# Layer norm totals on VectorE, two sets of token sums, no filler products, and the first two panels behind a norm side by side

## What was changed

GpSimd's part of the layer norms goes. VectorE adds up the tiles and the squares in the stream of its residual adds, and TensorE makes one set of sums of each of the two totals, two sets in place of five. The filler products leave the layer norms. In the RMS norm `r0` VectorE adds the seventh square to the total, so two sets of sums are made and not three. The first two panels behind a norm (of q and k, or gate and value) are computed side by side: the first half of both, with a weight unit each, tile by tile, then the second half of one and of the other; a step waits for the high or the low part alone. The weight units are stored in that order.

```diff
@@ -72,6 +72,9 @@
             for k0 in range(0, k // P, 2):
                 out.append((name, layer, k0, 2, c, 512))
 
+    def side_by_side(at):
+        out[at + 1], out[at + 2] = out[at + 2], out[at + 1]
+
     def ffn(layer):
         for c in range(0, D_FF, 256):
             fm("ffn_w_up", layer, D, c, c + 256)
@@ -88,7 +91,9 @@
     ffn(1)
     for l in range(2):
         rq, rv, rg, mqk, mv, mo, ga, gb = 0, 1024, 2048, 3072, 4096, 5120, 6152, 7176
+        beside_norm = len(out)
         fm("w_in_2", l, D, rq, rq + 1024)
+        side_by_side(beside_norm)
         tm("w_in_2", l, D, rv, rv + 1024)
         fm("w_in_2", l, D, mqk, mqk + 1024)
         tm("w_in_2", l, D, mv, mv + 1024)
@@ -341,8 +348,8 @@
         return u
 
     def gemm_fm(st, tiles, k_tiles, hi, lo, ready, evacuated, tile0=0, beside=None, after_panel=None,
-                in_third=None, split_end=False):
-        for panel in range(tiles // 2):
+                in_third=None, split_end=False, first=0):
+        for panel in range(first, tiles // 2):
             banks = [2 * (at["turn"] % 2), 2 * (at["turn"] % 2) + 1]
             at["turn"] += 1
             f0 = tile0 + 2 * panel
@@ -382,6 +389,38 @@
             if after_panel and panel == 0:
                 after_panel()
 
+    def gemm_two_panels(ready, panels):
+
+        banks = []
+        for _ in panels:
+            banks.append([2 * (at["turn"] % 2), 2 * (at["turn"] % 2) + 1])
+            at["turn"] += 1
+
+        def products(p, u, k, kt):
+            wh, wl = (t[u % HL][:, :].rearrange("p (k c) -> p k c", k=4) for t in (m.w_hi, m.w_lo))
+            for step, (wt, a) in enumerate(((wh, m.h_hi), (wh, m.h_lo), (wl, m.h_hi))):
+                w.wait_ge(*after(ready[step % 2], (ready[2], kt)))
+                for j, b in enumerate(banks[p]):
+                    if kt == 0 and step == 0:
+                        bank_is_free(b)
+                    mm = e.matmul(bank[b][:, :], wt[:, k, j * P:(j + 1) * P], a[:, kt, :],
+                                  start=kt == 0 and step == 0, stop=kt == DT - 1 and step == 2)
+            return mm
+
+        units = [unit_is_split(), unit_is_split()]
+        for k in range(4):
+            for p, u in enumerate(units):
+                mm = products(p, u, k, k)
+                if k == 3:
+                    mm.then_inc(*mark("gemm", ("unit", u)))
+        for p, (st, f0, evacuated) in enumerate(panels):
+            u = unit_is_split()
+            for k in range(4):
+                mm = products(p, u, k, 4 + k)
+            mm.then_inc(*mark("gemm", ("unit", u), ("tile", st, f0), ("tile", st, f0 + 1)))
+            for j, b in enumerate(banks[p]):
+                freed[b] = evacuated(f0 + j)
+
     def gemm_tm(st, hi, lo, ready, evacuated, beside):
         for panel in range(2):
             for kt0 in range(0, DT, 2):
@@ -423,10 +462,10 @@
                           start=first and tb == 0, stop=last, skip_group_check=True)
         mm.then_inc(*mark("sumsq", *keys))
 
-    def token_sums(b, tile, first, last):
+    def token_sums(b, tile):
         for tb in range(TB):
             mm = e.matmul(bank[b][:, tb:tb + 1], tile[:, tb * P:(tb + 1) * P], m.ones[:, 0:1],
-                          start=first and tb == 0, stop=last, skip_group_check=True)
+                          start=tb == 0, stop=True, skip_group_check=True)
         return mm
 
     def flush_squares(st):
@@ -563,6 +602,9 @@
         ready = ("h_hi", "h_lo", st)
         for panel in range(FT // 2):
             first = conv and panel == 0
+            if not conv and panel == 0:
+                gemm_two_panels(ready, [("g" + tag, 0, lambda f: ("gate_act", (tag, f))), ("v" + tag, 0, lambda f: ("value_in", (tag, f)))])
+                continue
             gemm_fm("g" + tag, 2, DT, m.h_hi, m.h_lo, ready, lambda f: ("gate_in" if conv else "gate_act", (tag, f)), 2 * panel,
                     beside=(lambda: flush_squares(st)) if first else None,
                     after_panel=(lambda: spread_for_products(st)) if first else None)
@@ -571,7 +613,7 @@
                 in_third=None if conv else lambda: centre("r" + str(int(tag) - 1), "dn" + tag), split_end=tag != "0")
 
     def centre(st, gemm):
-        w.wait_ge(*after("tally", (gemm, 3)))
+        w.wait_ge(*after("x_tally", (gemm, 3)))
         bank_is_free(SUM)
         e.matmul(bank[SUM][:, :], m.ones[:, :], m.tally[:, :], start=True, stop=True).then_inc(*mark("x_sum", st))
         freed[SUM] = ("centre", st)
@@ -580,37 +622,32 @@
         rest = attention(st)
         gemm_fm(st + "o", DT, DT, m.o_hi[st], m.o_lo[st], ("o_hi", "o_lo", st), lambda f: ("x_new", (st + "o", f)), beside=rest)
         ffn(str(layer), f"f{layer}", True)
-    flush_squares("r0")
+    w.wait_ge(*after("six_added", "r0"))
+    bank_is_free(SUMSQ)
+    sum_square(m.tally, True, False, ("r0", "tally"))
+    w.wait_ge(*after("squared", ("r0", 7)))
+    sum_square(m.scr[5], False, True, ("r0", 7))
+    freed[SUMSQ] = ("root", "r0")
     keep_clock(3)
     spread_inverse("r0")
     freed[SPREAD] = ("x_normed", ("r0", DT - 1))
     keep_clock(6)
 
     def layer_norm(st, gemm, clock_after):
-        w.wait_ge(*after("sq_pool", (st, 5)))
+        w.wait_ge(*after("x_tally", (gemm, 7)))
+        bank_is_free(SPREAD)
+        token_sums(SPREAD, m.tally).then_inc(*mark("sumsq", (st, "sum")))
+        w.wait_ge(*after("sq_sum", (st, 7)))
         bank_is_free(SUMSQ)
-        token_sums(SUMSQ, m.scr[0], True, False)
-        w.wait_ge(*after("tally", (gemm, 6)))
-        bank_is_free(SPREAD)
-        token_sums(SPREAD, m.tally, True, False)
-        w.wait_ge(*after("centred_sq", (st, 6)))
-        token_sums(SUMSQ, m.scr[1], False, False)
-        w.wait_ge(*after("x_new", (gemm, 7)))
-        token_sums(SPREAD, m.x[:, 7, :], False, True).then_inc(*mark("sumsq", (st, "sum")))
-        keep_clock(1)
-        w.wait_ge(*after("centred_sq", (st, 7)))
-        token_sums(SUMSQ, m.scr[2], False, True).then_inc(*mark("sumsq", (st, "squares")))
+        token_sums(SUMSQ, m.scr[0]).then_inc(*mark("sumsq", (st, "squares")))
         freed[SUMSQ] = ("var", st)
         freed[SPREAD] = ("mean_sq", st)
         w.wait_ge(*after("mean", st))
         bank_is_free(SUM)
         spread_columns(SUM, 212).then_inc(*mark("mean_row", st))
         freed[SUM] = ("recentred", (st, DT - 1))
-        keep_clock(2)
         spread_inverse(st)
         freed[SPREAD] = ("x_normed", (st, DT - 1))
-        if clock_after:
-            keep_clock(6)
 
     for layer in range(DEPTH):
         L = str(layer)
@@ -677,7 +714,8 @@
                 for _ in coming:
                     pass
 
-        gemm_fm("qk" + L, DT, DT, m.h_hi, m.h_lo, ready, lambda f: ("rope_copy", (L, f)))
+        gemm_two_panels(ready, [("qk" + L, f0, lambda f: ("rope_copy", (L, f))) for f0 in (0, 2)])
+        gemm_fm("qk" + L, DT, DT, m.h_hi, m.h_lo, ready, lambda f: ("rope_copy", (L, f)), first=2)
         gemm_tm("rv" + L, m.h_hi, m.h_lo, ready, lambda panel, t: ("v_act" if t % 2 else "v_dve", (L, panel, t)), begin("r"))
         finish("r")
 
@@ -966,7 +1004,7 @@
             centred_square(f, f)
         for f in (6, 7):
             w.wait_ge(*after("x_new", (gemm, f)))
-            w.wait_ge(*after("sq_pool", (st, f - 5)))
+            w.wait_ge(*after("sq_sum", (st, f - 5)))
             centred_square(f, f - 5)
         w.wait_ge(*after("sumsq", (st, "sum")))
         e.activation(stats[:, 212:216], bank[SPREAD][:, 0:TB], ACT.Copy, scale=-1.0 / D).then_inc(*mark("mean", st))
@@ -1177,6 +1215,10 @@
             for f, b in tiles:
                 w.wait_ge(*after("gemm", ("tile", gemm, f)))
                 e.tensor_tensor(m.x[:, f, :], m.x[:, f, :], bank[b][:, :], ALU.add).then_inc(*mark("x_new", (gemm, f)))
+                if st == "r0" and f == 6:
+                    w.wait_ge(*after("squared", (st, 6)))
+                    w.wait_ge(*after("tally", (st, ON_POOL - 1)))
+                    e.tensor_tensor(m.tally[:, :], m.tally[:, :], scr[4][:, :], ALU.add).then_inc(*mark("six_added", st))
             if gain:
                 for f, _ in tiles:
                     low_part(st, f, gain)
@@ -1191,7 +1233,26 @@
                 e.scalar_tensor_tensor(m.x[:, f, :], m.x[:, f, :], ALPHA, m.r_bc[:, :],
                                        ALU.mult, ALU.add).then_inc(*mark("prepared", (st, f)))
 
+        def add_x(f, first=False):
+            w.wait_ge(*after("x_new", (gemm, f)))
+            if first:
+                if f == 5:
+                    w.wait_ge(*after("x_sum", st))
+            else:
+                w.wait_ge(*after("x_tally", (gemm, f - 1)))
+            e.tensor_tensor(m.tally[:, :], m.x[:, f - 1, :] if first else m.tally[:, :], m.x[:, f, :],
+                            ALU.add).then_inc(*mark("x_tally", (gemm, f)))
+
+        def add_square(f, s):
+            w.wait_ge(*after("centred_sq", (st, f)))
+            if f > 1:
```

(25 more changed lines are left out.)

## The computation

```python
def _layer_norm(x, g, b):
    xf = x.astype(jnp.float32)
    mu = xf.mean(-1, keepdims=True)
    var = jnp.square(xf - mu).mean(-1, keepdims=True)
    return ((xf - mu) * lax.rsqrt(var + NORM_EPS_2) * g.astype(jnp.float32) + b.astype(jnp.float32)).astype(x.dtype)
...
for l in range(DEPTH):
    proj = x @ w_in[l]
    ...
    mix = (gate_a * y_ret + gate_b * y_ml) @ w_out[l]
    x = _layer_norm(DEEPNORM_ALPHA * x + mix, ln1_g[l], ln1_b[l])
    gu = x @ w_gate_up[l]
    hidden = jax.nn.silu(gu[..., :D_FF_2]) * gu[..., D_FF_2:]
    x = _layer_norm(DEEPNORM_ALPHA * x + hidden @ w_down[l], ln2_g[l], ln2_b[l])
```

## Baseline

| what | before |
|---|---|
| time, median of 3 runs | 3202.93 us (3202.74 to 3203.75) |
| profiled execution: its own time | 3203.11 us |
| its span | 3201.3 us |
| TensorE busy | 3135.0 us (98%) |
| VectorE, ScalarE, GpSimd busy | 1551.0, 1118.1, 114.1 us |
| product of 128x512 in the panels (L370) | 390 to 392 ns each, overlapping: 24 in a row take 5.5 us |
| fillers (L416) | 39 products, 14.6 us |
| column sums (L428) | 160 products of 128x1 in four norms, 25.3 us |
| VectorE add of 128x512 in a norm (L1468) | 0.60 us on the chain |

### One profiled run, no edit

One profiled execution on the slowest core, in us unless ns is written; L12 is line 12 of the kernel. 1 busy time (PEld: TensorE's weight loads), 2 busy tenths in 40 slices (PEclk: granted clock), 3 DMA queues, 4 the chain that ended last, 5 costly groups with the idle time before them and its releaser, 6 DMA issues.

```text
span 3201.3 us, 35270 instructions
## 1 busy us (share of the span) xinstructions
PE 3135.0 (98%) x14047; PEld 2522.9 (79%) x14047; DVE 1551.0 (48%) x2271; ACT 1118.1 (35%) x1728; POOL 114.1 (4%) x85
## 2 busy tenths in 40 slices
PE   8989999999999999999999999999999999999998
PEld 6748888887688888877888878887777888878887
DVE  5574775355557752554424443323554424443333
ACT  3353443223544432234323342222334323332222
POOL 1001000100010000000000100001000000100001
PEclk9999999999999999999999999999999999999999
DMA  5302222343022222412222223322312232323221
GB/s 187 113 7 84 100 93 99 99 134 97 7 86 101 97 99 95 136 47 79 77 95 92 86 86 99 99 93 99 114 55 69 80 98 87 98 79 99 92 96 63
DMA packets 86338, 289.31 MB, mean 90 GB/s; under 512 B 11304, under 2 KB 11320, under 8 KB 85920
## 3 DMA queue, kind: packets, MB, share of 16 engines
q1 hardware_dynamic: 83584, 278.96, 27.3%
q0 software_dynamic: 1440, 6.00, 0.5%
q10 hardware_dynamic: 1152, 2.10, 0.2%
HBM read 272.33 MB, written 2.10 MB: 86 GB/s over the span
## 4 chain that ended last, share of the span: by engine, by line
PE 92%; DVE 4%; ACT 2%; POOL 1%; issue 1%; DMA 0%; ACTq 0%; POOLq 0%; DVEq 0%
PE banks L370 76%; PE banks L400 8%; PE banks L662 2%; PE banks L442 1%; PE banks L473 1%; PE banks L641 1%; PE banks L497 1%; PE banks L428 1%; PE banks L485 1%; DVE x_resid L1482 1%; DVE x_resid L1468 0%; PE banks L688 0%; PE banks L714 0%; ACT prob_e L807 0%; DMA x_resid<-x_fm 0%
## 5 line engine op out<-in xcount | busy, mean ns | idle before, releaser
L1159 DVE TENSOR_TENSOR w_lo<-w_raw,w_hi 128x1024 fp32r<-128x1024 f32 (+1 forms) x512 | 621.1, 1224 | 966.7 <-ACT w_hi L754 965.4
L754 ACT ACTIVATE w_hi<-w_raw 128x1024 fp32r<-128x1024 f32 (+1 forms) x512 | 527.2, 1041 | 883.7 <-PE banks L370 798.9
L370 PE MATMUL banks<-h_hi,w_hi 128*128 128x512 f32 x2432 | 755.7, 392 | 20.8 <-DVE h_lo L1206 10.6
L370 PE MATMUL banks<-h_lo,w_hi 128*128 128x512 f32 x2432 | 751.2, 390 | 0.0
L370 PE MATMUL banks<-h_hi,w_lo 128*128 128x512 f32 x2432 | 750.5, 390 | 0.0
L370 PEld LDWEIGHTS banks<-h_hi,w_hi 128*128 128x128 f32 x2432 | 455.4, 189 | 121.4 <-issue 22.8
L370 PEld LDWEIGHTS banks<-h_lo,w_hi 128*128 128x128 f32 x2432 | 458.1, 188 | 96.1
L370 PEld LDWEIGHTS banks<-h_hi,w_lo 128*128 128x128 f32 x2432 | 457.7, 188 | 95.6
L370 PE MATMUL banks<-hid_hi,w_hi 128*128 128x512 f32 x692 | 213.8, 390 | 0.0
L370 PE MATMUL banks<-hid_hi,w_lo 128*128 128x512 f32 x692 | 213.1, 389 | 0.0
L370 PE MATMUL banks<-hid_lo,w_hi 128*128 128x512 f32 x692 | 213.0, 389 | 0.0
(11 more groups left out here) (270 smaller groups left out, 3044.0 us busy)
## 6 DMA issues: line engine op xcount, KB each, us to landing
w_raw<-weights SPq DMA_DIRECT2D x496, 512.0 KB, 3.5
scratch<-scratch SPq DMA_DIRECT2D x128, 64.0 KB, 2.0
w_raw<-weights SPq DMA_DIRECT2D x16, 256.0 KB, 2.6
scratch<-scratch SPq DMA_DIRECT2D x32, 128.0 KB, 2.3
x_resid<-x_fm ACTq DMA_DIRECT2D x8, 256.0 KB, 10.3
decay<-tables POOLq DMA_DIRECT2D x2, 1024.0 KB, 6.7
y_fm<-x_resid SPq DMA_DIRECT2D x8, 256.0 KB, 2.0
rope<-tables POOLq DMA_DIRECT2D x2, 512.0 KB, 4.6
```

The source lines that it names most:

```text
L370: mm = e.matmul(bank[b][:, :], wt[:, k, j * P:(j + 1) * P], a[:, kt, :], start=kt == 0 and step == 0, stop=kt == k_tiles - 1 and step == 2)
L754: e.activation(m.w_hi[u % HL][:, 0:n], m.raw[u % RAW][:, 0:n], ACT.Copy).then_inc(*mark("w_hi", u))
L1159: e.tensor_tensor(m.w_lo[u % HL][:, 0:n], m.raw[u % RAW][:, 0:n], f32(m.w_hi[u % HL][:, 0:n]), ALU.subtract).then_inc(*mark("w_lo", u))
```

## A guess before measuring

TensorE, busy for 98% of the span, was taken to bound the kernel, with gains in the four layer norms. 2 x (2.8 + 3.1) + (4.8 + 3.1) + 2.9 - 0.6 - 6 = 16 us gave 3187 us, between 3179 and 3195.

## Measured

The edit saved 0.50% of the run time.

The changed kernel takes 3188.68 us (median of 5 runs, 3185.20 to 3190.92) where the kernel before takes 3202.93 us (median of 5). The ratio is 0.9950, 95% interval 0.9936 to 0.9965: 14.25 us faster.

A forecast was written before the change was run, and what follows sets the result against it.

The forecast's parts named there:

- the shorter chains of four layer norms: Four layer norms: VectorE's totals, two sets of sums and no fillers let normalising start earlier, 13.3 us in all.
- the two panels side by side after the price of a low clock: First two panels behind three norms: 3.1 us won each, less 2 us each for slow first products.
- a loss of 0.6 us in the RMS norm: Final RMS norm: one add more stands ahead of its last tile, costing 0.6 us.
- The first norm of a layer: First norm of layer 0: VectorE has both totals at about 1849.0, normalising starts at 1854.2, a gain of 2.8 us.
- The norm behind the first gated feed-forward: Norm after the first down projection: VectorE ends near 2227.6, normalising starts at 2232.7, a gain of 4.8 us.
- The last norm: Last layer norm, which has no panels behind it: a gain of 2.9 us.
- the one on the two panels: First two panels behind three norms: twelve products cover VectorE's tile every 1.92 us, 21.8 us in all, 3.1 won each.
- The 2 us for the low clock in each place: First products behind three norms: without fillers they start at the low clock for some 4 us, costing 2 us each.
- The feared case: Low clock over 20 us behind each norm: both panels at half speed, 20 us more each, 3240 us; slower 0.04.

## Review

### Why the prediction was right, and which of its terms were not

The forecast was 3187 us between 3179 and 3195; measured were 3188.68 us. It had 13.3 us from the shorter chains of four layer norms, 3.3 us from the two panels side by side after the price of a low clock, and a loss of 0.6 us in the RMS norm; the traces show 13.48, 2.16 and a loss of 1.11. The total held, and the main gain lies where it was forecast, but several of the terms were off, and that they partly cancelled is luck.

The main cause of the measured gain: the chain from the last product of the residual to the first normalised tile is shorter in all four layer norms, by 4.21, 3.12, 3.10 and 3.05 us: 13.48 us of the 14.4 us by which the traced spans differ (14.25 us between the medians). In the first norm of layer 0 the column sums and what lay between them took 5.6 us of TensorE (1846.83 to 1852.48) and take 1.95 us, the spreads and the fillers took 4.5 us and take 3.1, and the sums begin 2.1 us behind the last product where they began 1.2 us behind it. In the trace of the kernel before, the first set of sums and then the chain (L428 column sums, L416 fillers, L442 spreads):

```profile
1846.83 1.05 PE L428 MATMUL banks<-ones,scratch 128*128 128x1 f32 x8 [0.85 <-POOL scratch L1736]
...
1848.05 2.84 PE banks L428 x24
1850.89 0.24 PE banks L416
1851.13 1.34 PE banks L428 x8
1852.48 1.92 PE banks L442 x8
1854.39 0.85 PE banks L416 x2
1855.24 1.72 PE banks L442 x8
```

With the panels one after the other, but the totals by VectorE, two sets of sums and no fillers, the kernel takes 3188.17 us: that part alone carries the result. Over the four norms this chain also moves with the moment at which the clock falls: with the old norms it takes 48.37 us in the kernel before and 52.70 us where only the panels are changed, and with the new ones 32.44 to 37.35 us in five kernels, so the norms win 11 us or more in every pairing. Taking only the fillers out of the kernel before left it at 50.06 us, longer than in the kernel before and 2.6 us shorter than where only the panels are changed, so the fillers are a small part of the gain at most. VectorE's totals and the two sets of sums were not run apart from each other.

GpSimd's adds beside VectorE's scale-and-adds in the first norm of layer 0 before, and the same scale-and-adds in the changed kernel:

```profile
1832.34 5.00 POOL L1736 TENSOR_TENSOR scratch<-scratch,scratch 128x512 f32<-128x512 f32 x3 [4.67 <-ACT scratch L957]
1832.72 5.78 DVE L1191 SCALAR_TENSOR_TENSOR x_resid<-x_resid,inverse_rms 128x512 f32<-128x512 f32 x4
...
1833.75 2.49 DVE L1233 SCALAR_TENSOR_TENSOR x_resid<-x_resid,inverse_rms 128x512 f32<-128x512 f32 x4
```

Point by point:

- The first norm of a layer was to win 2.8 us and won 4.21 and 3.10. The forecast took GpSimd's last add before for one of the squares; it adds a tile to the tile total (L1747) and holds up the second of the five sets of sums, behind which the other three stand in order. VectorE had the total of the squares 2.7 us behind the last product where 3.4 were assumed. A likely reason, which no run shows alone, is that GpSimd no longer works beside it: four scale-and-add operations on the residual tiles took 5.78 us in this norm in each of three kernels where GpSimd adds, and take 2.49 us in each of five where it does not. The Trainium skill, SBUF — State Buffer, section SBUF: two separate sides, states that VectorE, in an operation with two inputs in SBUF, and a GpSimd operation that reads SBUF share one port pair, which one of them holds for a whole instruction; the two durations agree with that, and no run here took GpSimd away alone.
- The norm behind the first gated feed-forward was to win 4.8 us and won 3.12. The totals were ready about when expected: 4.8 us (tiles) and 5.45 us (squares) behind the last product, where 5.1 us were assumed for both. But the two sets of sums took 3.57 us at a granted clock of 0.50, where 1.5 us were counted in every norm; in the first norm, at 1.00, they took 1.95 us. The spreads took 3.46 us, near the 3.6 counted. This step failed by leaving the low clock out of the sums.
- The last norm was to win 2.9 us and won 3.05; the RMS norm was to lose 0.6 and lost 1.11. A square by ScalarE (0.64 us) and an add (0.69 us) stand between its last two tiles now, which the forecast counted as one add. Here too the clock takes part: in the three traces with the old sums of the RMS norm the first product behind it starts 7.5 to 9.0 us behind the last one of the residual (7.5 where the clock stays at 1.00), in the five with the new sums 8.95 to 9.98 us.
- The step that failed most is the one on the two panels: "twelve products take 2.73 us and cover VectorE", worth 3.1 us behind each of three norms, less 2 us for the low clock. With the panels alone in the kernel before, and the clock at 1.00 when they start, they win 1.05 to 1.08 us each. The reason left out is the fourth weight unit, which the last 24 products of the two panels need. ScalarE rounds it only behind eight shifts of the residual, and its low part is ready 20.8 us behind the first normalised tile. One after the other, the panels reach it 22.1 us behind that tile; side by side they could at 19.3 us, as the kernel shows in which it is rounded earlier and the clock is at 1.00. So TensorE waits 1.4 us for it, and 1.0 us more for the first tile's low part, which starting on the high part does not avoid.
- The 2 us for the low clock in each place are not seen either. The first products do run at 0.50 for the most part, but they mainly take up the time in which the fourth unit is late: with six fillers back, the clock is at 1.00 and the stretch from the first normalised tile to the third panel falls by 0.03 to 0.72 us only. With the fourth unit rounded early and no fillers, the low clock shows its price: that stretch takes 26.38, 26.23 and 25.79 us, 1.0 to 1.6 us more than with the fillers back as well. With the fourth unit rounded early and the fillers back, both losses are gone, the stretch falls to 24.8 us from 26.5 to 27.2, and the kernel takes 3180.30 us. So 3.1 - 2 = 1.1 us a place was near the measured 0.75, 1.05 and 0.36 by two errors that offset each other, which is luck. At high clock and with the unit in time the panels are worth 27.5 - 24.8 = 2.7 us each.

The feared case, a low clock that lasts through both panels, did not come: in the first norm of layer 0 it is back at 1.00 by the window that begins at 1862 us, 6.5 us behind the first product.

### What to carry to other kernels

When an engine is kept waiting for its first inputs, look at the inputs of the next stage as well: two panels side by side reach their last weight unit earlier (19.3 us behind the first normalised tile and not 22.1), and the producer's queue had other work ahead of it. Two losses that overlap hide each other, so mending one shows little (1.0 and 2.1 us here in three places together, and 6.1 us with both mended); mend both before judging either. Where single runs vary by more than the effect, as here, measure the stage between two marks in the trace and not only the time.

### What was not expected of the hardware

In the layer norm the clock falls while the column sums keep TensorE busy, and it stays low while they go on. Windows in the first norm of layer 0 (stretch, us, busy by engine, PEclk, DMA), of the kernel before and then of the kernel with the panels alone:

```profile
1849.00:1851.00 2.00, 2.00 (x20) 1.97 (x20) 0.00 (x0) 0.07 (x1) 0.00 (x0) 1.00 0.00 0
1851.00:1853.00 2.00, 2.00 (x12) 2.00 (x11) 0.16 (x1) 0.46 (x3) 0.00 (x0) 0.54 0.00 0
...
1843.00:1845.00 2.00, 1.50 (x12) 1.42 (x13) 0.22 (x1) 0.63 (x1) 1.50 (x2) 1.00 0.34 139
1845.00:1847.00 2.00, 2.00 (x12) 2.00 (x11) 0.00 (x0) 0.00 (x0) 0.00 (x0) 0.50 0.00 0
1847.00:1849.00 2.00, 2.00 (x11) 2.00 (x11) 0.00 (x0) 0.00 (x0) 0.00 (x0) 0.50 0.00 0
```

With the panels alone, the last product of the residual starts at 1842.11 us and the clock is at 0.50 from the window at 1845 us on, when two of the five sets of sums have begun. In the kernel before, the last product starts at 1845.60 us and the clock is still at 1.00 in the window from 1849 to 1851 us, at the end of which the last set begins (1850.97 us). The sums and spreads of that norm are the same in both kernels, and yet it takes 13.56 us from the last product to the first normalised tile in one and 11.39 in the other. The Trainium skill, TensorE: Matmul & The Clock Gate, Part 1, states that the moment of the change differs from run to run; these two traces, of two kernels with the same instructions there, are in line with that.
